# Top-16 pair search over 80 numbered candidates instead of 256, first gather index issued alone, one weight split moved, and a gain multiplied in PSUM

**Trace summary.** How to read it: one execution, slowest core, us unless ns; L and a number is a source line. 1 busy time by engine, 2 the same in 40 slices (tenths; PEclk the granted TensorE clock), 3 DMA queues, 4 the chain that set the end, 5 groups by cost and what they waited for, 6 DMA issues and landing times.

```text
span 692.0 us, 7126 instructions; the slowest of 8 cores (677.1 to 692.0 us)
## 1 busy us (share of the span) xinstructions
PE 540.4 (78%) x2446; PEld 358.8 (52%) x2446; DVE 405.5 (59%) x892; ACT 295.0 (43%) x632; POOL 202.0 (29%) x155
## 2 busy tenths in 40 slices
PE   6999999999999844775975866866866765966665
PEld 5998989988898842431432422422423321422244
DVE  4965486454343386747747738648638557653456
ACT  5731725442246334443534433534443443543243
POOL 0000112050007542333433433523433334343111
PEclk8999999799999976999899998998999999899988
DMA  8843133330098949999999999999999999999970
GB/s 230 291 135 132 34 133 99 121 107 18 7 310 271 311 151 308 325 347 330 340 336 330 344 334 351 322 331 345 321 340 337 332 337 325 338 342 339 339 254 31
DMA packets 33494, 178.62 MB, mean 258 GB/s; under 512 B 3745, under 2 KB 10418, under 8 KB 13362
## 3 DMA queue, kind: packets, MB, share of 16 engines
q0 software_dynamic: 18432, 134.23, 57.6%
q1 hardware_dynamic: 14882, 43.81, 19.8%
q10 hardware_dynamic: 144, 0.14, 0.1%
HBM read 177.24 MB, written 0.52 MB: 257 GB/s over the span
## 4 chain that ended last, share of the span: by engine, by line
PE 43%; DMA 36%; DVE 13%; ACT 6%; issue 2%; SPq 0%; POOL 0%; DVEq 0%; ACTq 0%
DMA x_rows<-in_experts,x_expert 32%; PE ps L1616 11%; PE ps L931 8%; PE ps L940 5%; DVE x_rows L1511 5%; PE ps L959 3%; PE ps L1129 2%; PE ps L1666 2%; PE ps L1117 2%; PE ps L1225 1%; DMA m_late_raw<-in_w_chunks 1%; DMA big_raw<-in_xT 1%; PE ps L1095 1%; PE ps L1083 1%; ACT x_diag L1382 1%
## 5 line engine op out<-in xcount | busy, mean ns | idle before, releaser
L1616 PE MATMUL ps<-x_rows,x_diag 128*128 128x512 f32 x508 | 265.5, 652 | 108.8 <-ACT x_diag L1382 108.5
L1511 DVE CUSTOM_DVE_ANT_0 x_rows<-x_rows,xg 128x1024 f32<-128x1024 f32 x128 | 155.9, 1223 | 147.7 <-DMA x_rows<-in_experts,x_expert 147.3
L1340 POOL DMA_INDIRECT x_rows<-in_experts,x_expert x128 | 147.2, 1150 | 249.8 <-PE ps L1616 242.0
L1616 PEld LDWEIGHTS ps<-x_rows,x_diag 128*128 128x128 f32 x508 | 94.2, 204 | 234.2 <-ACT x_diag L1382 159.6
L1373 ACT ACTIVATE x_acts<-x_dots,s_norm 128x1 f32<-128x1 f32 x128 | 37.7, 295 | 221.2 <-DVE x_dots L1511 220.4
L931 PE MATMUL ps<-w_H,big 128*128 128x256 f32 x320 | 64.8, 298 | 0.0
L1588 PE MATMUL ps<-big,hT 128*128 128x256 f32 x168 | 55.8, 435 | 7.2 <-POOL big L191 7.0
L931 PEld LDWEIGHTS ps<-w_H,big 128*128 128x128 f32 x320 | 53.9, 203 | 0.7 <-issue 0.6
L1382 ACT ACTIVATE x_diag<-s_ident,x_weight 128x128 f32<-128x128 f32 x127 | 51.1, 402 | 4.2
L931 PE MATMUL ps<-w_L,big 128*128 128x256 f32 x160 | 47.0, 294 | 0.0
L1588 PEld LDWEIGHTS ps<-big,hT 128*128 128x128 f32 x168 | 30.7, 219 | 27.1 <-issue 19.9
(11 more groups left out here) (292 smaller groups left out, 824.5 us busy)
## 6 DMA issues: line engine op xcount, KB each, us to landing
w_L_raw<-in_w_chunks SPq DMA_DIRECT2D x13, 1024.0 KB, 8.0
big_raw<-in_w_chunks SPq DMA_DIRECT2D x8, 1024.0 KB, 9.9
big_raw<-in_xT SPq DMA_DIRECT2D x7, 512.0 KB, 11.9
big_raw<-in_x_before SPq DMA_DIRECT2D x6, 512.0 KB, 4.4
w_H_raw<-in_w_chunks SPq DMA_DIRECT2D x3, 1024.0 KB, 10.3
m_late_raw<-in_w_chunks SPq DMA_DIRECT2D x2, 1024.0 KB, 10.0
x_rows<-in_experts,x_expert POOLq DMA_INDIRECT x128, 13.5
m_k_raw<-in_w_chunks SPq DMA_DIRECT2D x1, 1024.0 KB, 10.1
```

What stands on the lines that cost most here:

```text
L1340: nc.gpsimd.indirect_dma_start(rows[i % RING][:], None, a["experts"], bass.IndirectOffsetOnAxis(ap=expert[:, i:i + 1], axis=0))\
L1511: V.tensor_tensor_reduce(out=u, in0=u, in1=xg[:], scale=1.0, scalar=0.0, op0=ALU.mult, op1=ALU.add, accum_out=dots[:, i:i + 1]).then_inc(m ...
L1616: last = mm(ps[:, 4 + half, :], diag[i % DIAG][:], rows[i % RING][:, D + half * BANK:D + (half + 1) * BANK], start=(i == 0), stop=(i == LA ...
```

**Timings so far.**

| what | value |
|---|---|
| time, median of 3 runs (lowest to highest) | 689.67 us (689.06 to 691.0) |
| the profiled execution: its own time / its span, slowest core | 693.8 us / 692.0 us |
| spans of the 8 cores | 677.1 to 692.0 us |
| busy PE, DVE, ACT, POOL (share of the span) | 78%, 59%, 43%, 29% |
| chain that ended last: PE, DMA, DVE, ACT | 43%, 36%, 13%, 6% |
| first and last gather issued (L1340) | 256.2 and 648.4 us |
| POOL idle ahead of the gathers / of it ended by PE L1616 | 249.8 / 242.0 us |
| a gather from issue to landing, lowest, median, highest | 7.4, 13.5, 18.2 us |
| DMA, mean rate over the span / in the slices of the expert stage | 258 GB/s / 321 to 351 GB/s |

**Computes.**

```python
x = x + concat([gla(h), dilated_attention(h)]) @ w_out          # mixers; gla ends in rms_norm(oa, g_gla_out) * silu(ra)
# PEER: product-key retrieval of single-neuron experts, on hf = rms_norm(x)
qr = (hf @ w_q).reshape(t, 8, 2, 128)                           # 8 heads, 2 halves
sc = einsum('thcd,hcnd->thcn', qr, sub_keys)                    # 128 scores for each half
s_top, i_top = lax.top_k(sc, 16)
cand = s_top[:, :, 0, :, None] + s_top[:, :, 1, None, :]        # 16 x 16 pairs
cand_idx = i_top[:, :, 0, :, None] * 128 + i_top[:, :, 1, None, :]
best, pos = lax.top_k(cand.reshape(t, 8, 256), 16)
expert_idx = take_along_axis(cand_idx, pos)
gates = softmax(best)
a = einsum('td,thkd->thk', hf, u_table[expert_idx])
x = x + einsum('thk,thkd->td', gelu(a) * gates, v_table[expert_idx])
x = x + (p @ w_ple_proj) * sigmoid(rms_norm(x) @ w_ple_gate)
out = rms_norm(x)
```

**Modification.** The pairs of a head are sought among 80 candidates: the 8 x 8 corner of the two lists, and an edge of 8 on either side (row 0 and column 0 with places 8 to 15 of the other list). Beside each candidate value lies its expert number (`ids`), so that `locate` compares the place found with one iota, multiplies by `ids` and sums once. The first 8 experts come from the corner alone; for head 0 this is done before places 8 to 15 of the lists are known. The number of head 0's best pair is `ids[0]`; it is written and signalled alone, so that POOL asks for slot 0 first. The splits of query chunk 1 follow those of chunk 0 on ACT and POOL in the mixer stage, into another place; before, they were done in the expert stage. The multiplication by `g_gla` acts on the head outputs in PSUM, ahead of the inverse roots, instead of on `opened` in SBUF behind the wait for ACT's Silu.

```diff
--- before.py
+++ after.py
@@ -53,7 +53,9 @@
 RANK = 16
 KEYS, PH, TOPK = 128, 8, 16
 SLOTS = PH * TOPK
-CN = TOPK * TOPK
+HALF = TOPK // 2
+CORNER = HALF * HALF
+CN = CORNER + 2 * HALF
 PLE = 256
 KP = PLE // P
 PATTERNS = ((128, 1), (512, 4), (2048, 16))
@@ -118,6 +120,7 @@
     gate = ((("H", 0), t[5]), (("H", 1), ("L", 0)), (("H", 2), own_span), (t[3], ("L", 1)))
     places.update({C_OUT + i: at for i, at in enumerate(out)})
     places.update({C_WQ + h: (raw[h], t[4] if h in range(2, PH, 2) else t[1]) for h in range(PH)})
+    places[C_WQ + 1] = raw[1], ("H", 2)
     places[C_PLE] = t[2], ("L", 2)
     places.update({C_GATE + i: at for i, at in enumerate(gate)})
     return places
@@ -475,7 +478,7 @@
                 pool.wait_ge(m["xb_hi"], i + 1)
                 G.tensor_tensor(x_before[t][1], x_before_raw[t], x_before[t][0].bitcast(F32), ALU.subtract)\
                     .then_inc(m["xb_lo"], 1)
-            for n in W.ON_POOL[:-2]:
+            for n in W.ON_POOL[:-1]:
                 W.lo(pool, n)
 
         def scalar(act):
@@ -648,6 +651,7 @@
             W.hi(act, C_OUT + 3)
             cat_hi(1)
             W.hi(act, C_WQ)
+            W.hi(act, C_WQ + 1)
             for c in range(NC_):
                 act.wait_ge(m["x_turned"], c + 1)
                 A(hT[0][:, 2 * c:2 * c + 2, :], columns(x_turned(ps, c)), ACT.Copy).then_inc(m["hT_hi"], 1)
@@ -854,6 +858,10 @@
             def heads_roots():
 
                 dve.wait_ge(m["o_summed"], GH)
+
+                for j in range(2):
+                    heads = ps[:, 4 + j, 0:CW].rearrange("p (c d) -> p c d", c=GP)
+                    TT(heads, heads, g_gla.rearrange("p (c j d) -> p c j d", c=GP, j=2)[:, :, j, :], ALU.mult)
                 steps(TS(o_v[:], o_v[:], 1.0 / GDV, EPS, ALU.mult, ALU.add))
                 steps(inverse_root(nc, steps, o_v[:], o_y[:], o_t[:], o_h[:]))
 
@@ -896,7 +904,6 @@
             cat_lo(0)
             heads_roots()
             dve.wait_ge(m["opened"], 1)
-            steps(TT(opened, opened, g_gla, ALU.mult))
             open_heads()
             cat_lo(1)
             dve.wait_ge(m["peer_in"], 16)
@@ -1266,12 +1273,13 @@
         scores = [sb(f"x_scores{i}", [P, 2, KEYS]) for i in range(2)]
         rest = sb("x_rest", [P, 2, KEYS])
         top_v, top_u, top_f = sb("x_top_v", [P, 2, TOPK]), sb("x_top_u", [P, 2, TOPK], U32), sb("x_top_f", [P, 2, TOPK])
-        cand = sb("x_cand", [P, TOPK, TOPK])
+
+
+        cand, ids = sb("x_cand", [P, CN]), sb("x_ids", [P, CN])
         best, best_u = sb("x_best", [P, TOPK]), sb("x_best_u", [P, TOPK], U32)
-        part_u, part = sb("x_part_u", [P, 2, TOPK], U32), sb("x_part", [P, 2, TOPK])
-        hot, cand_rest = sb("x_hot", [P, 2, TOPK // 2, TOPK]), sb("x_cand_rest", [P, CN])
-        found = sb("x_found", [P, 2, TOPK])
-        iota_i, iota = sb("x_iota_i", [P, TOPK], I32), sb("x_iota", [P, TOPK])
+        best_f = sb("x_best_f", [P, TOPK])
+        hot, cand_rest = sb("x_hot", [P, HALF * CN]), sb("x_cand_rest", [P, CN])
+        iota_i, iota = sb("x_iota_i", [P, CN], I32), sb("x_iota", [P, CN])
         expert_f, expert = sb("x_expert_f", [P, TOPK]), sb("x_expert", [P, SLOTS], I32)
         over, total = sb("x_over", [P, TOPK]), sb("x_total", [P, PH])
         gate = sb("x_gate", [P, SLOTS])
@@ -1291,7 +1299,9 @@
 
         SPLIT = {(PH - 3, 13): C_PLE, (PH - 2, 4): C_GATE, (PH - 2, 12): C_GATE + 1}
 
-        HALF = TOPK // 2
+
+        def expert_signals(i):
+            return i + 1 if i < 2 else i // HALF + 2
 
         names = ("q_copied q_turned iota x_scaled turned hT_hi hT_lo summed rstd dve q_done qr_ready s_done "
                  "s_ready dots_done geled weighed diag_ready rows_used half_used expert_ready gate_ready over_ready exped "
@@ -1327,13 +1337,12 @@
 
             for done in s["mix_done"]:
                 pool.wait_ge(*done)
-            nc.gpsimd.iota(iota_i[:], pattern=[[1, TOPK]], base=0, channel_multiplier=0).then_inc(m["iota"], 1)
+            nc.gpsimd.iota(iota_i[:], pattern=[[1, CN]], base=0, channel_multiplier=0).then_inc(m["iota"], 1)
             pool.wait_ge(m["iota"], 1)
             nc.gpsimd.tensor_copy(iota[:], iota_i[:]).then_inc(m["iota"], 1)
-            W.lo(pool, C_WQ + 1)
             for i in range(SLOTS):
-                if i % HALF == 0:
-                    pool.wait_ge(m["expert_ready"], i // HALF + 1)
+                if i == 1 or i % HALF == 0:
+                    pool.wait_ge(m["expert_ready"], expert_signals(i))
                 if i >= RING:
 
                     pool.wait_ge(m["rows_used"], i - RING + 1)
@@ -1383,7 +1392,6 @@
 
             query(0)
             score(0)
-            W.hi(act, C_WQ + 1)
             softmax(0)
             query(1)
             score(1)
@@ -1445,7 +1453,7 @@
                 inverse_root(nc, steps, norm[:, i, 4:5], norm[:, i, 5:6], norm[:, i, 6:7], norm[:, i, 7:8]).then_inc(m["rstd"], 1)
                 dve.wait_ge(m["rstd"], i)
 
-            def pick(h):
+            def pick_first(h):
 
                 dve.wait_ge(m["s_ready"], h + 1)
                 src = scores[h % 2]
@@ -1453,9 +1461,13 @@
                     last = V.max(top_v[:, c, 0:8], src[:, c, :])
                 steps(last)
                 for c in range(2):
-                    V.max_index(top_u[:, c, 0:8], top_v[:, c, 0:8], src[:, c, :])
+                    last = V.max_index(top_u[:, c, 0:8], top_v[:, c, 0:8], src[:, c, :])
+                steps(last)
+
+            def pick_rest(h):
+
                 for c in range(2):
-                    last = V.match_replace(rest[:, c, :], top_v[:, c, 0:8], src[:, c, :], LOWEST)
+                    last = V.match_replace(rest[:, c, :], top_v[:, c, 0:8], scores[h % 2][:, c, :], LOWEST)
                 steps(last)
                 for c in range(2):
                     last = V.max(top_v[:, c, 8:16], rest[:, c, :])
@@ -1464,38 +1476,58 @@
                     last = V.max_index(top_u[:, c, 8:16], top_v[:, c, 8:16], rest[:, c, :])
                 steps(last)
 
-            def combine(h, half):
-
-                flat = cand[:].rearrange("p i j -> p (i j)")
-                if half == 0:
-                    wide = [P, TOPK, TOPK]
-                    V.tensor_copy(top_f[:], top_u[:])
-                    steps(TT(cand[:], top_v[:, 0, :].unsqueeze(2).to_broadcast(wide),
-                             top_v[:, 1, :].unsqueeze(1).to_broadcast(wide), ALU.add))
-                    steps(V.max(best[:, 0:8], flat))
-                    steps(V.max_index(best_u[:, 0:8], best[:, 0:8], flat))
-                else:
-                    steps(V.match_replace(cand_rest[:], best[:, 0:8], flat, LOWEST))
-                    steps(V.max(best[:, 8:16], cand_rest[:]))
-                    steps(V.max_index(best_u[:, 8:16], best[:, 8:16], cand_rest[:]))
-                    TS(over[:], best[:], best[:, 0:1], None, ALU.subtract).then_inc(m["over_ready"], 1)
+            def corner(h):
+
+                def square(t):
+                    return t[:, 0:CORNER].rearrange("p (i j) -> p i j", i=HALF)
+
+                def pairs(t):
+                    return (t[:, 0, 0:HALF].unsqueeze(2).to_broadcast([P, HALF, HALF]),
+                            t[:, 1, 0:HALF].unsqueeze(1).to_broadcast([P, HALF, HALF]))
+
+                V.tensor_copy(top_f[:, :, 0:HALF], top_u[:, :, 0:HALF])
+                steps(TT(square(cand), *pairs(top_v), ALU.add))
+                rows_of, cols_of = pairs(top_f)
+                last = V.scalar_tensor_tensor(out=square(ids), in0=rows_of, scalar=float(KEYS), in1=cols_of,
+                                              op0=ALU.mult, op1=ALU.add)
+                if h == 0:
+                    steps(last)
+                    V.tensor_copy(expert[:, 0:1], ids[:, 0:1]).then_inc(m["expert_ready"], 1)
+                steps(V.max(best[:, 0:HALF], cand[:, 0:CORNER]))
+                steps(V.max_index(best_u[:, 0:HALF], best[:, 0:HALF], cand[:, 0:CORNER]))
+                steps(V.tensor_copy(best_f[:, 0:HALF], best_u[:, 0:HALF]))
+
+            def edges(h):
+
+                steps(V.tensor_copy(top_f[:, :, HALF:TOPK], top_u[:, :, HALF:TOPK]))
+                for c in range(2):
+                    at = slice(CORNER + c * HALF, CORNER + (c + 1) * HALF)
+                    value, number = ([t[:, c, 0:1].to_broadcast([P, HALF]), t[:, 1 - c, HALF:TOPK]] for t in (top_v, top_f))
+                    if c:
+                        number.reverse()
+                    TT(cand[:, at], *value, ALU.add)
+                    last = V.scalar_tensor_tensor(out=ids[:, at], in0=number[0], scalar=float(KEYS), in1=number[1],
+                                                  op0=ALU.mult, op1=ALU.add)
+                steps(last)
+                steps(V.match_replace(cand_rest[:], best[:, 0:HALF], cand[:], LOWEST))
+                steps(V.max(best[:, HALF:TOPK], cand_rest[:]))
+                steps(V.max_index(best_u[:, HALF:TOPK], best[:, HALF:TOPK], cand_rest[:]))
```

(40 more changed lines are left out.)

**Effect.** Change in run time: -1.2%.

The changed kernel takes 681.41 us (median of 4 runs, 681.11 to 683.11) against 689.69 us: 8.3 us less, a ratio of 0.9878 with a 95% interval of 0.9857 to 0.9899. On a second chip it took 683.53 us against 693.2 us (0.9863, 0.9847 to 0.9879). The profiled execution after took 681.64 us, a typical one; that of before took 693.8 us, 4.1 us above its median, so the two traces lie further apart (12 us) than the times. In some executions the cores of one die ran at a lower granted clock and took longer; the ratios leave them out.

The account below looks back on a forecast made before the run. It took the expert stage as a closed ring of row traffic with nearly full DMA engines, bound by its start; 5.5 + 2.5 - 0.8, about 7.2 us less, gave 682.5 us, range 679 to 686.5 us.

Parts of the forecast that it names:

- The bottleneck and the moment that counts: Expert stage: a closed ring of row traffic, POOL waiting for PE's row buffers, DMA nearly full; its start time counts.
- The search of head 0: Ahead of the first gathers: slot 0 asked for about 2.2 us after the first maximum, 8 us earlier; slot 1 about 6.
- the ring's shift: Start of expert-stage row traffic: set by slot 1 and later, 5 to 6 us earlier, as slot 0 is one row.
- the idle gap that it had read: Before the row traffic: DMA idle for about 9 us, from 249 to 258, while DVE searches head 0.
- The cast behind POOL's split: In head 0's search: a 32-element cast of 3.5 us ends with POOL's weight split; with the split moved, that wait goes.
- The gain in PSUM: Mixer stage: multiplying by g_gla in PSUM instead of 4.1 us beside POOL's split saves 2 us, perhaps 3.
- The longer locates inside the ring: Expert stage, per head: DVE gains about 0.5 us of work, inside its waits for rows; under 1 us in all.
- its way to be slower: Expert stage: longer locates delay dot products 1.5 us per head for 7 heads, early gathers collide; 692 us, chance slower 0.02.
- The sum: Whole kernel: 5.5 for the earlier row traffic, plus 2.5 for the mixer, minus 0.8 for locates, about 7.2 us saved.

Follow-up runs that it names:

- the changed kernel's second execution: The whole change measured once more, on a second chip, against the kernel before: 683.53 us, ratio 0.9863 (0.9847 to 0.9879).

**Why the prediction was right, and where one term was too small.**

**Main cause.** The expert stage carries 134 MB of rows through DMA engines that are full, so its end follows the moment from which they run without a gap. Before, they stood idle for about 8 us (mean of the cores) between the last weight loads and the first rows, while VectorE searched the pairs of head 0. The change closes that gap: from 4 us ahead of the first maximum of that search (its first instruction) to 75 us behind it the engines moved 26.5 MB instead of 23.7 MB, 8.3 us at 337 GB/s, and the last gather was issued 392.2 us behind that maximum instead of 401.0 us. The kernel went from 689.69 to 681.41 us. Each edit that opened the gap again moved the last gather by about the bytes that were missing at 75 us, compared with the changed kernel's second execution (391.2 us): signalling slot 0 with the others 0.6 MB (1.8 us at that rate) and 1.9 us, putting the two splits of query chunk 1 back into the expert stage 1.2 MB (3.6 us) and 4.1 us, putting the old search back 1.3 MB (3.9 us) and 4.9 us. That the stage is full was tested as well: with 1.47 MB of additional loads the ratio to the kernel before rose from 0.9863 to 0.9946, 5.7 us, where a ring with room would have hidden them.

**The rate in the stage hardly changed.** The stretch from 300 to 620 us of the kernel before and of the changed kernel, on the slowest core of each (columns: stretch, its length, busy times and counts of PE, PEld, DVE, ACT, POOL, clock, DMA share, GB/s):

```profile
300.00:620.00 320.00, 229.30 (x575) 101.76 (x574) 200.22 (x484) 139.28 (x357) 120.08 (x101) 0.94 0.99 335
```

```profile
300.00:620.00 320.00, 231.33 (x575) 102.44 (x574) 205.76 (x486) 139.81 (x358) 124.17 (x103) 0.93 0.99 338
```

335 and 338 GB/s at a DMA share of 0.99, and VectorE's busy time in it grew (200.2 to 205.8 us): the gain does not come from a cheaper search inside the ring. From slot 16 to slot 127 it took 346.5 us before and 344.9 us after, at 335.9 and 337.2 GB/s in the mean of the cores. That 1.6 us is not the search either: with the old search put back into the changed kernel the same stretch took 345.0 us. What it is stays open.

**The bottleneck and the moment that counts, right.** The prediction said that the stage is a ring with nearly full DMA engines and that its start decides. The idle gap closed and the cost of additional bytes, both above, bear it out.

**The search of head 0, right in time.** It said slot 0 would be asked for 2.2 us behind the first maximum and slot 1 about 6 us earlier than before. The trace has 2.2 us, and 6.4 us. For the passes of the first locate on 512 elements it said 0.7 us, "by scaling" the 0.43 us of 256 elements. Scaled by elements that would be 0.86 us; measured were 0.69 us, so the figure was better than its reason.

**The worth of that search, too small.** It took 5 to 6 us for the ring's shift, that of slot 1, since "slot 0 is only one row". This term was too small. In the mean of the cores slot 1 was asked for 6.4 us earlier, slot 16 by 7.1 us and slot 127 by 8.8 us, 1.6 us of which arose behind slot 16 and is not explained. With slot 0 signalled together with the others the kernel took 686.1 us instead of 683.5 us on the same chip, although slot 1 moved by 1.3 us only; the last gather moved by 1.9 us. One row is 1.05 MB, 3.1 us of full engines. That is the most that carrying it in idle time can save; the run shows that slot 0 counts, not that it saves all of that. By the prediction's own reason, bytes, the term should have been the idle gap that it had read: 9 us on its core, of which about 8 us were closed in the mean of the cores.

**The cast behind POOL's split, right.** It read a cast of 3.5 us as waiting for the split of a weight chunk on GpSimd (POOL), and counted it as gone. The cast took 0.18 us, also with all 32 elements in the old search, once the split had moved ahead. With the splits put back the kernel took 686.9 us, 3.4 us more, and a cast of 8 elements took 3.93 us, ending 0.03 us behind the split; the split also stood ahead of the first gather on GpSimd's own queue. The Trainium skill, "SBUF — State Buffer", section "Who interferes with whom", says that a `cast` can enter a mode that needs the port pair shared with GpSimd, and that a `tensor_tensor` with both inputs in SBUF contends with GpSimd's reads, while an instruction with at most one SBUF input outside those modes does not. The traces agree: the multiplication of two SBUF tiles took 4.09 us beside a split, and `open_heads` (the gate applied to the head outputs), with one input in PSUM, 1.12 us for its four instructions beside a split of 4.60 us. The multiplications moved to PSUM took 0.75 us, but GpSimd stood idle then, so they show nothing of the rule.

**The gain in PSUM, at the lower edge.** It counted 2 to 3 us for the multiplication by the gain of the mixer's norm, which stood ahead of the transposes of TensorE. The stretch from the end of the Silu (ACT's last step ahead of it) to the first maximum shrank from 22.5 us to 21.0 us in the mean of the cores; with the multiplication put back it was 23.2 us, against 21.0 to 21.5 us. That is 1.5 to 2.2 us. The kernel with it took 686.4 us, 2.9 us more, from two executions, while the mean of the spans of the cores did not rise; so what the part earns in the whole time is not settled.

On some cores TensorE's clock is part of it. The stretch behind TensorE's wait of 2.0 us before, on the slowest core, and the corresponding stretch after, where there is no wait (columns: stretch, length, busy PE (count), PEld, DVE, ACT, POOL, granted clock, DMA share, GB/s):

```profile
core 7: us, PE busy (x) PEld busy (x) DVE busy (x) ACT busy (x) POOL busy (x), PEclk, DMA share, GB/s
...
227.00:230.30 3.30, 3.29 (x14) 3.11 (x15) 0.69 (x1) 2.31 (x2) 3.19 (x1) 0.54 0.95 323
```

```profile
core 5: us, PE busy (x) PEld busy (x) DVE busy (x) ACT busy (x) POOL busy (x), PEclk, DMA share, GB/s
...
225.50:229.00 3.50, 3.50 (x29) 3.35 (x29) 0.69 (x1) 2.41 (x2) 3.50 (x2) 1.00 0.98 337
```

In 3.3 us behind the wait TensorE did 14 instructions at a granted clock of 0.54, close to its lower level of 1.2 GHz; without the wait it did 29 in 3.5 us at 1.00, the level of 2.4 GHz. This core is no typical one: of the eight cores before, three waited 2.0 us and five 1.3 to 1.4 us, and the clock fell on this one alone. With the multiplication put back it fell on two of the four cores that waited 2.0 us (0.51 in the 3.3 us behind the wait); their stretches took 24.6 and 25.5 us, those of the other six 22.2 to 23.0 us. In the changed kernel no core waited and none fell. Why the clock fell on some and not on others no run shows.

**The longer locates inside the ring, a cost that did not come.** It charged 0.8 us, from 0.5 us more work of VectorE for each head. The work was larger than that: the search of a head grew from 10.8 to 11.7 us, 0.9 us, and VectorE's busy time in the whole kernel stayed the same (405.5 and 405.3 us) only because the multiplication and the cast no longer wait for GpSimd. Yet slot 16 to slot 127 took 344.3 to 344.9 us with the new search and 345.0 us with the old one: the additional work lies in waits for rows. So its way to be slower (locates that delay the ring, early gathers that only collide with the last weight loads, 692 us) did not come either; the early gathers were carried in the idle gap.

**The sum.** 5.5 + 2.5 - 0.8 gave 7.2 us, measured 8.3 us (9.7 us on the second chip). On the first chip the 7.2 us lie inside the interval of the measurement (7.0 to 9.9 us); on the second they lie outside it (8.4 to 10.6 us). By the traces the search term was too small by 2 to 3 us, the cost of the locates 0.8 us too large, the mixer's term up to 1 us too large; the last error offset part of the other two, which was luck. The parts taken out one at a time cost 5.0 us (search and early slot 0), 3.4 us (splits) and 2.9 us (gain). They add up to 11.3 us, more than the whole, but each has an error of 1.6 us or more. At the last gather the search (3.9 to 4.9 us) and the splits (4.1 us) add up to 8 to 9 us, the whole shift there; so the traces show no overlap between them.

**What to carry to other kernels.**

Where DMA engines are full in a stage, look for the last gap ahead of it and fill that gap with the stage's own bytes: the worth of an earlier start was the idle time closed, not the shift of any one instruction. A single transfer whose address is known early is worth asking for alone, if it runs while the addresses of the others are still computed; here a row of 3.1 us earned 1.9 us at the last gather, 1.3 us of which slot 1 moved too. Work on GpSimd ahead of its first gather cost twice here, as its queue runs in order and as a cast and a two-input multiplication of VectorE on SBUF waited for it; operations with an operand in PSUM did not. Before reading a cost of the clock, look at all cores: the slowest one can be the exception. And a search that does more work can still be the faster one, if it is the first answer that is waited for.

**What the runs showed of the hardware.**

- Three loads of 0.49 MB inside a stage with a DMA share of 0.99 cost 5.7 us with an error of 1.6 us; rows and loads together moved at 336 GB/s, by which the bytes alone take 4.4 us.
- A cast of 8 elements took 3.93 us beside a GpSimd operation on SBUF of 4.49 us; MAX8 on 64 elements, which started with the same operation, took 0.22 us.
- A wait of 2.0 us of TensorE was followed by a granted clock of 0.51 to 0.54 on three cores and of 1.00 on four (the kernel before and the one with the multiplication put back).
- Behind an idle gap of the gathers the DMA rate was lower for a while: 288 GB/s between 28 and 32 us behind the first maximum with the search of before (mean of the cores), 334 GB/s in the changed kernel.
